# Loads of a query stage in another order: all x tiles and two weight chunks at once, eight halves of x in flight, key weights spread out

**Trace summary.** One profiled execution on the slowest core, in us unless ns is written; L12 is line 12 of the kernel. 1 busy time (PEld: TensorE's weight loads), 2 busy tenths in 40 slices (PEclk: granted clock), 3 DMA queues, 4 the chain that ended last, 5 costly groups with the idle time before them and its releaser, 6 DMA issues. The chain is left out here.

```text
span 3038.7 us, 44861 instructions; the slowest of 8 cores (3003.6 to 3038.7 us)
## 1 busy us (share of the span) xinstructions
PE 2488.4 (82%) x14640; PEld 1185.2 (39%) x14640; DVE 1296.9 (43%) x2565; ACT 1199.1 (39%) x1702; POOL 938.3 (31%) x1246
## 2 busy tenths in 40 slices
PE   2368589989989999404998888877999999999996
PEld 0134233434433333102776544343444444444442
DVE  4153344665758658591337852352212211211213
ACT  1201245656646666303778840242222222222223
POOL 1211132322210000001004632044545544554555
PEclk8688799999999999656999999998999999999998
DMA  5984457656453443008222249503363354355332
GB/s 108 187 137 90 116 150 180 164 159 181 117 122 91 101 81 74 26 0 253 96 94 96 100 121 240 96 1 70 58 99 67 56 87 80 56 81 86 56 56 111
DMA packets 180912, 314.85 MB, mean 104 GB/s; under 512 B 55760, under 2 KB 138064, under 8 KB 168784
## 3 DMA queue, kind: packets, MB, share of 16 engines
q0 software_dynamic: 65136, 141.63, 28.6%
q1 hardware_dynamic: 115552, 170.35, 17.6%
HBM read 396.30 MB, written 57.28 MB: 149 GB/s over the span
## 5 line engine op out<-in xcount | busy, mean ns | idle before, releaser
L2302 PE MATMUL bkT<-hmT,wu 128*128 128x512 bf16 x2048 | 447.0, 380 | 2.0 <-DVE hmT L2119 2.0
L1238 DVE TENSOR_SCALAR_CACHE_REDUCE junkI<-score,bis 128x512 uint8<-128x512 f32 (+7 forms) x144 | 376.1, 2612 | 27.3 <-POOL score L1128 11.4
L1944 POOL TENSOR_TENSOR x<-et,x 128x512 f32<-128x512 f32 x256 | 335.3, 1311 | 166.7 <-ACT et L137 166.7
L1342 PE MATMUL pmC<-wkd,xT 128*128 128x512 bf16 x1536 | 377.6, 390 | 3.9 <-ACT ki_tok L250 3.9
L1200 ACT ACTIVATE relu<-pz 128x1024 bf16<-128x1024 f32 x288 | 295.1, 1025 | 163.8 <-PE pz L1440 159.7
L1567 ACT ACTIVATE PT<-pS 128x1024 bf16<-128x1024 f32 (+3 forms) x352 | 295.8, 869 | 72.5 <-PE pS L1648 41.3
L2316 PE MATMUL bkF<-wd,aT 128*128 128x512 bf16 x1224 | 287.1, 384 | 22.3 <-POOL aT L1938 20.7
L2302 PEld LDWEIGHTS bkT<-hmT,wu 128*128 128x128 bf16 x2048 | 200.9, 98 | 245.4 <-issue 5.4
L2153 DVE TENSOR_TENSOR x<-bkF,x 128x512 f32<-128x512 f32 x153 | 105.7, 691 | 425.9 <-PE bkF L2316 425.8
L2019 ACT ACTIVATE rt<-bkT 128x512 f32<-128x512 f32 x128 | 76.6, 598 | 379.7 <-PE bkT L2302 379.7
L1938 POOL TENSOR_TENSOR aT<-rt 128x512 bf16<-128x512 f32 x128 | 132.9, 1038 | 282.0 <-ACT rt L2019 282.0
(11 more groups left out here) (249 smaller groups left out, 3231.8 us busy)
## 6 DMA issues: line engine op xcount, KB each, us to landing
xT<-xT POOLq DMA_DIRECT2D x64, 512.0 KB, 6.8
xk<-x_all SPq DMA_DIRECT2D x32, 1024.0 KB, 6.7
wu<-w_up POOLq DMA_DIRECT2D x16, 2048.0 KB, 19.0
wd<-w_down POOLq DMA_DIRECT2D x16, 2048.0 KB, 27.5
Vm_scr<-Vm_st SPq DMA_DIRECT2D x8, 1032.0 KB, 6.4
V<-Vm_scr SPq DMA_DIRECT2D x8, 1032.0 KB, 7.3
V<-Vd_scr SPq DMA_DIRECT2D x8, 1032.0 KB, 8.8
xh<-xq SPq DMA_DIRECT2D x16, 512.0 KB, 6.6
```

Of the source, the lines that this page charges most:

```text
L1238: dve.tensor_scalar(out=junk_t[:, 0:n], in0=sc[:, 0:n], scalar1=bs[:, 3:4], scalar2=0.0, op0=ALU.is_ge, op1=ALU.add, accum_out=bs[:, 4:5]) ...
L1342: i = pe.matmul(pc_r[m % 3][:, 0:n], lhsT=x[:, c, :], rhs=w[:, c, :], start=c == 0, stop=c == 15)
L1944: pool.tensor_tensor(out=xs, in0=et_r[e % 2][:], in1=xs, op=ALU.add).then_inc(p_dx, 1)
L2302: i = pe.matmul(pu_r[k % 3][:], lhsT=wu[:, c, fb * 128:(fb + 1) * 128], rhs=hmT[:, c, half * 512:(half + 1) * 512], start=c == 0, stop=c = ...
```

**Starting point.**

| what | value |
|---|---|
| median of 3 runs | 3309.28 us (3250.11 to 3415.88) |
| the profiled execution, its own time | 3040.27 us |
| its span, slowest core (core 3) | 3038.7 us |
| spans of the 8 cores | 3003.6 to 3038.7 us |
| TensorE (PE) busy, core 3 | 2488.4 us, 82% |
| VectorE (DVE), ScalarE (ACT), GpSimd (POOL) busy | 43%, 39%, 31% |
| mean granted TensorE clock, core 3 | 0.924 |
| DMA, mean over the span | 104 GB/s |

**Task.**

```
h = rmsnorm(x, g_mix)                     # x: (2, 4096, 2048) f32
c_q, c_kv, k_rope, q_d, k_d, v_d, q_idx, k_idx, w_idx = split(h @ w_in)
a  = mla_mixer(c_q, c_kv, k_rope, ...)    # q = rmsnorm(c_q) @ w_qb; kv = rmsnorm(c_kv) @ w_kvb
bb = dsa_mixer(q_d, k_d, v_d, q_idx, k_idx, w_idx, ...)
x  = x + concat(a, bb) @ w_out
x  = x + cross_attention(rmsnorm(x), rmsnorm(mem))
x  = x + relu(rmsnorm(x) @ w_up)**2 @ w_down
y  = rmsnorm(x)
```

**Modification.**

- POOL issues all eight xqT tiles and chunk 1 at the start; chunk 2 and wqb stay behind r_comp(3), chunk 3 behind r_comp(7), chunk 4 behind m = 15. ld_xq and ld_wc get a semaphore for each load.
- xh has eight buffers in place of two; they lie where wkd0 and wkd1 are loaded later.
- wk0 goes out after m = 11, wkd0 after m = 19, wkd1 after m = 23, wkv after m = 27.
- The x tiles 0 to 3 of the key stage are loaded in the query stage by SP (at m = 26, 29, 32, 35) into xk_q, squared by ScalarE (m = 28, 31, 34, 37) and turned into factors by POOL (m = 30, 33, 36, 39). The key stage starts with tile 4.

```
@@ buffers
+    def r_tile(pool, t):
+        pool.wait_ge(a_xk, t + 1)
+        pool.tensor_scalar(out=colx(1, t), in0=colx(0, t), scalar1=1.0 / D, scalar2=EPS, op0=ALU.mult, op1=ALU.add).then_inc(p_rk, 1)
+        pool.wait_ge(p_rk, 2 * t + 1)
+        pool.tensor_tensor(out=colx(2, t), in0=colx(1, t), in1=mhalf[:], op=ALU.pow).then_inc(p_rk, 1)
...
-    xh_r = [at("xh%d" % i, B + 512 + 4096 * i, [128, 1024], F32) for i in range(2)]
+    xh_r = [at("xh%d" % i, F0 + 12288 + 4096 * i, [128, 1024], F32) for i in range(8)]
+    xk_q = at("xkQ", B + 512, [128, D], F32)
@@ SP, query stage
                 for i in range(2 * NQ):
-                    if i >= 2:
-                        sp.wait_ge(a_xh, i - 1)
-                    sp.dma_start(out=xh_r[i % 2][:], in_=xq[...]).then_inc(ld_xh[i % 2], 16)
+                    if i >= 8:
+                        sp.wait_ge(a_xh, i - 7)
+                    sp.dma_start(out=xh_r[i % 8][:], in_=xq[...]).then_inc(ld_xh[i % 8], 16)
...
                 for m in range(8, 42):
+                    if m in (26, 29, 32, 35):
+                        t = (m - 26) // 3
+                        if t:
+                            sp.wait_ge(a_xk, t)
+                        sp.dma_start(out=xk_q[:], in_=x_all[t * 128:(t + 1) * 128, :]).then_inc(ld_xk, 16)
@@ POOL, query stage
                 xq_load(2)
                 xq_load(3)
+                for s in range(4, NQ):
+                    xq_load(s)
+                wq_load(1)
...
                 for s in range(NQ):
-                    if s < 4:
-                        pool.wait_ge(ld_xq[s], 16)
-                        xq_load(s + 4)
                     if s + 1 < NQ:
                         r_slot(s + 1)
                     r_comp(s)
                     if s == 3:
-                        wq_load(1)
                         pool.wait_ge(a_tab, 4)
                         wq_load(2)
...
                 pool.wait_ge(pe_q, 8)
                 wq_load(3)
-                pool.dma_start(out=wk0[:]..., in_=wk0_d).then_inc(ld_wk, 16)
...
                 for m in range(8, 16):
                     sums_i(m)
+                    if m == 11:
+                        pool.dma_start(out=wk0[:]..., in_=wk0_d).then_inc(ld_wk, 16)
                 pool.wait_ge(pe_q, 16)
                 wq_load(4)
-                pool.dma_start(out=wkd[0][:]..., in_=wkd_d[0]).then_inc(ld_wk, 16)
-                pool.dma_start(out=wkv[:]..., in_=w_kvb).then_inc(ld_wk, 16)
-                pool.dma_start(out=wkd[1][:]..., in_=wkd_d[1]).then_inc(ld_wk, 16)
...
                     sums_i(m)
+                    if m in (19, 23):
+                        k = (m - 19) // 4
+                        pool.dma_start(out=wkd[k][:]..., in_=wkd_d[k]).then_inc(ld_wk, 16)
+                    if m == 27:
+                        pool.dma_start(out=wkv[:]..., in_=w_kvb).then_inc(ld_wk, 16)
...
+                    if m in (30, 33, 36, 39):
+                        r_tile(pool, (m - 30) // 3)
@@ ScalarE, query stage
+                    if m in (28, 31, 34, 37):
+                        t = (m - 28) // 3
+                        act.wait_ge(ld_xk, 16 * (t + 1))
+                        act.activation(out=xk_q[:], in_=xk_q[:], func=AF.Square, accum_out=colx(0, t)).then_inc(a_xk, 1)
@@ key stage
-                x_load(0)
                 cs_load(0)
                 cs_load(1)
-                for t in range(1, 5):
-                    x_load(t)
+                x_load(4)
...
-                for t in range(4):
-                    r_tile(t)
...
-                for t in range(4):
-                    x_square(t)
```

More of the change, by code:

```diff
@@ L259, in build_program @@
         ld_const = sem("ld_const")
-        ld_xh = [sem("ld_xh0"), sem("ld_xh1")]
-        ld_xq = [sem("ld_xq%d" % s) for s in range(4)]
+        ld_xh = [sem("ld_xh%d" % i) for i in range(8)]
+        ld_xq = [sem("ld_xq%d" % s) for s in range(NQ)]
         ld_wq = [sem("ld_wq%d" % i) for i in range(4)]
+        ld_wc = [sem("ld_wc%d" % j) for j in range(1, 5)]
         ld_wqb = sem("ld_wqb")
@@ L371, in xq_load @@
                 def xq_load(s):
-                    pool.dma_start(out=xqT[:, s, :, :].rearrange("p c n -> p (c n)"), in_=xqT_d[s]).then_inc(ld_xq[s % 4], 16)
+                    pool.dma_start(out=xqT[:, s, :, :].rearrange("p c n -> p (c n)"), in_=xqT_d[s]).then_inc(ld_xq[s], 16)
                 def wq_load(j):
-                    pool.dma_start(out=wq_r[j % 3][:].rearrange("p c n -> p (c n)"), in_=wq_ch[j]).then_inc(ld_wq[j - 1], 16)
+                    pool.dma_start(out=wq_r[j % 3][:].rearrange("p c n -> p (c n)"), in_=wq_ch[j]).then_inc(ld_wc[j - 1], 16)
                 xq_load(0)
@@ L415, in _ @@
                 wq_load(3)
-                pool.dma_start(out=wk0[:].rearrange("p c n -> p (c n)"), in_=wk0_d).then_inc(ld_wk, 16)
                 def sums_i(m):
@@ L431, in _ @@
                     sums_i(m)
+                    if m == 11:
+                        pool.dma_start(out=wk0[:].rearrange("p c n -> p (c n)"), in_=wk0_d).then_inc(ld_wk, 16)
                 pool.wait_ge(pe_q, 16)
                 wq_load(4)
-                pool.dma_start(out=wkd[0][:].rearrange("p c n -> p (c n)"), in_=wkd_d[0]).then_inc(ld_wk, 16)
-                pool.dma_start(out=wkv[:].rearrange("p c n -> p (c n)"), in_=w_kvb).then_inc(ld_wk, 16)
-                pool.dma_start(out=wkd[1][:].rearrange("p c n -> p (c n)"), in_=wkd_d[1]).then_inc(ld_wk, 16)
                 for m in range(16, 40):
@@ L444, in _ @@
                     sums_i(m)
+                    if m in (19, 23):
+                        k = (m - 19) // 4
+                        pool.dma_start(out=wkd[k][:].rearrange("p c n -> p (c n)"), in_=wkd_d[k]).then_inc(ld_wk, 16)
+                    if m == 27:
+                        pool.dma_start(out=wkv[:].rearrange("p c n -> p (c n)"), in_=w_kvb).then_inc(ld_wk, 16)
                     if m == 31:
@@ L458, in sq_half @@
                 def sq_half(i):
-                    act.wait_ge(ld_xh[i % 2], 16 * (i // 2 + 1))
-                    act.activation(out=xh_r[i % 2][:], in_=xh_r[i % 2][:], func=AF.Square, accum_out=colq(i % 2, i // 2)).then_inc(a_xh, 1)
+                    act.wait_ge(ld_xh[i % 8], 16 * (i // 8 + 1))
+                    act.activation(out=xh_r[i % 8][:], in_=xh_r[i % 8][:], func=AF.Square, accum_out=colq(i % 2, i // 2)).then_inc(a_xh, 1)
                 table(0)
@@ L1048, in xT_next @@
                     xT_load(pool, i)
-                def r_tile(t):
-                    pool.wait_ge(a_xk, t + 1)
-                    pool.tensor_scalar(out=colx(1, t), in0=colx(0, t), scalar1=1.0 / D, scalar2=EPS, op0=ALU.mult, op1=ALU.add).then_inc(p_rk, 1)
-                    pool.wait_ge(p_rk, 2 * t + 1)
-                    pool.tensor_tensor(out=colx(2, t), in0=colx(1, t), in1=mhalf[:], op=ALU.pow).then_inc(p_rk, 1)
                 def r_comp(t):
@@ L1104, in _ @@
                                 if k is not None and g + 1 < NQ:
-                                    r_tile(4 * (g + 1) + k)
+                                    r_tile(pool, 4 * (g + 1) + k)
                     if T == NS1 - 7:
```

16 lines of the change are left out of this document (8 added, 8 removed).

**Predicted.** The prediction took waits for transfers in the query stage, with neither TensorE nor DMA full, as the bound. Its terms, 44 + 32.6 - 10 - 3 + 22 = 86 us, taken from a 3309.28 us median, gave 3223 us, range 3145 to 3300.

**Outcome.** New time over old: 0.9683, so faster.

The changed kernel takes 2945.38 us, the median of four runs (2938.33 to 2950.98). The ratio to the kernel before is 0.9683, with a 95% interval from 0.9653 to 0.9714: 96 us or 3.2% less (91 us by the difference of the two times). The profiled execution of the changed kernel took 2950.56 us, with spans from 2909.6 (core 1) to 2949.0 us (core 6). I read core 3, as before (span 2931.9 us, before 3038.7), and core 6 where it differs. Lines have moved by 10 to 26: main(m) is L675 now, the squares L481, the copies of cqT L602 and of qiT_st L582.

The account below looks back on a forecast made before the run.

Parts of the forecast that it names:

- What bounds, and the front: Query stage: waits on transfers bound it; earlier x halves start main(8) at 106 us, 44 us earlier (bounds 30 to 49).
- Rival A: Front: last x halves land behind chunk 2 and wqb, main(8) at 120, saving 72 us, 3237 us; chance 0.15.
- back to back after 67.6: Sign in the front: ScalarE squares xh2 to xh9 without waits once its last table ends at 67.6 us.
- Part 2, 32.6 saved: Query stage: spreading the key weight loads removes TensorE's 32.62 us stand behind the store of qiT_st.
- Part 2's own 10 us: Query stage: cost of store queues closed by each spread weight load, 10 us (bounds 0 to 35).
- part 3's 3 us of DMA time: Query stage: cost of 4 MB of early x tiles sharing DMA with stores, 3 us (bounds 0 to 8).
- Rival B: Query stage: windows of the spread weight loads cost 7 us each, 35 in all; saving 61 us, 3248; chance 0.18.
- Part 3, 22 us: Key stage: early factors remove TensorE's 23.62 us pause after the first macros, saving 22 us (bounds 18 to 23.6).
- The sum: Whole kernel: 44 + 32.6 - 10 - 3 + 22 = 86 us saved; bounds 38 to 105.
- shifted as a block: Sign after the query and key stages: everything later moves earlier as a whole, so the 86 us reach the end.
- rival C: Key stage: VectorE's mask search starts no earlier, so the 22 us go; saving 64 us, 3245; chance 0.08.
- Rival D: After 350 us: a lower granted TensorE clock (0.924 to 0.89) repays all 86 us, or makes it slower; chance 0.05.

Follow-up runs that it names:

- e9: Changed kernel with two halves of x in flight and xqT tiles 4 to 7 and chunk 1 issued late, as before: 2984.7 us.
- e6: Changed kernel with chunk 2 and wqb issued behind the sixth r_comp in place of the fourth: 2939.9 us.
- e2: Changed kernel with the key weights issued together again, wk0 behind chunk 3 and wkd0, wkv, wkd1 behind chunk 4: 2974.4 us.
- e1: Changed kernel with the key statistics (x tiles 0 to 3) loaded, squared and made into factors in the key stage again: 2963.3 us.
- e8: Changed kernel with wkd0 and wkd1 both issued at m = 19, one double window in place of two: 2957.9 us.

**Why the prediction came out as it did.**

- **What bounds, and the front.** Held. I had xh15 landed at 96 and main(8) at 106, 44 us earlier; core 3 squared it at 95.21 and started main(8) at 105.50, the median core at 101.7. e9 gives the front back at 45.8 us. Rival A was not all wrong: on cores 0 and 1 the last halves did fall behind chunk 2 (main(8) at 114.7 and 108.8), and e6 shows that as a race. It stayed short of 120.
- **The squares "back to back after 67.6".** Nearly: core 3 waited twice, 4.2 us in sum; core 0 waited 14.6 us for one of the last.
- **Part 2, 32.6 saved.** Held: the stall is gone from every core, and e2 brings it back at 31 to 33 us. The 36.5 us "behind one copy" are two waits, 32.6 and 3.9 us; the sum rightly used the first alone.
- **Part 2's own 10 us and part 3's 3 us of DMA time.** The 10 us were mis-sized, too dear; the 3 us were about right. From main(8) to the key stage core 3 fell from 199.7 to 172.7 us; less the 32.6 that leaves 5.6 us paid in place of 13. The pauses stand at one place above all (4.24 us at 147.6, in wk0's window, as I had said of wk0), chunk 4, wkd0 and wkd1 cost 0.4 us in sum behind qiT_st, and e1 prices the x tiles at some 4 us on other cores. How core 3's 5.6 us split between the two is known only roughly. Rival B, 7 us a window, is refuted; e8 shows at what length it would have been right.
- **Part 3, 22 us.** Held: 23.6 us on core 3, 21.7 to 25.4 in e1.
- **The sum.** 86 us forecast, 96 measured by the ratio (87 to 105 by its interval), 91 by the two times. On core 3 the terms came to 44.7 + 27.0 + 23.6 = 95.3 us at the fourth macro, where I had 44 + 19.6 + 22; some 11 us more came by the end of its span, which no experiment was made for. The median span of the eight cores fell by 93 us (3022.3 to 2929.0). One figure beside the sum is a slip: the prediction lets the query stage end at 276, and its own terms give 349.9 - 44 - 32.6 + 10 + 3 = 286 us for the start of the key stage; core 3 started it at 278.21.
- **Later stages "shifted as a block".** Held: the mask's wait is as long as before and 100.9 us earlier, and the rest of the span is 2627 to 2665 us in all kernels that keep part 3, whether their key stage starts at 267 or at 339. That refutes rival C.
- **Rival D.** Refuted: core 3's mean clock went from 0.924 to 0.940, not down, and 2300 to 2500 us is at 0.99 as before.
- **The predicted time.** The step that failed is the base, not the saving: "I take the 86 us in full from" the median of 3309 gave 3223 us, and the profile's own 2954 us lies 3.4 us from the changed kernel's profiled 2950.56. That it lies so near is in part luck: two cores of that execution had the clock of 0.81 (last section), and the two runs whose cores all had means of 0.938 or more took 2940.20 and 2938.33 us. I had the two bases 9% apart before me and put the range round the one that no trace stood behind; its lower end, 3145, lies over 100 us above both 3036.7 and 3040.27. The two chances of faster and same should have gone by the profile's 2.8% alone.

**What to carry to other kernels.**

A DMA engine that takes turns between queues by pieces makes a store of many small pieces wait for the whole of a load of few large ones; spread such loads so that each window is shorter than what the store buffers cover (here 13 us against 14 us of steps), and the windows cost little, while two in one cost 13 to 15 us. Before moving work off an idle stretch of an engine, look at the DMA share of that stretch and fill it with the transfers that are waited for later; here, with 0.96 to 0.97 over the first 100 us, earlier compute gave nothing. And where the parts of a change remove different waits on one path, undo each part alone: here they gave 39, 29 and 18 us, 86 of the 91 us of the whole.

**What the runs showed of the hardware that was not expected.**

**A third clock.** On cores 6 and 7 of the changed kernel's profile TensorE was never idle from 200 to 250 us and yet had a granted clock of 0.81, neither of the two levels of 1.2 and 2.4 GHz. Windows of core 6, then of core 3:

```profile
200.00:250.00 50.00, 50.00 (x219) 22.06 (x217) 14.05 (x57) 14.38 (x25) 6.15 (x20) 0.81 0.74 169
```

```profile
200.00:250.00 50.00, 46.47 (x242) 21.92 (x240) 12.26 (x50) 16.30 (x28) 10.06 (x29) 1.00 0.84 192
```

```profile
171.30 4.37 PE L675 MATMUL pmQ<-wq,xqT 128*128 128x512 bf16 x16
...
177.08 4.38 PE L675 MATMUL pmQ<-wq,xqT 128*128 128x512 bf16 x16
...
243.72 4.38 PE L675 MATMUL pmQ<-wq,xqT 128*128 128x512 bf16 x16
```

Each main took 4.37 or 4.38 us in place of 3.62, evenly, from 160 to 286 us; 21 of them make 16 us, and core 6, which is the slowest, starts its key stage at 296.24 us. Cores 2 and 3 of e1 read the same (0.81 and 4.38 us), and its cores 0 and 1 had that clock for up to 109 us at a time between 2828 and 2950 us; it was always a pair of neighbours, in these two of the fourteen profiles. The one other run of the changed kernel above 2950 us had its lowest mean clocks (0.931 and 0.934) on cores 2 and 3. The Trainium skill (TensorE: Matmul & The Clock Gate, "Part 1: The HAM clock gate") states that the gate grants the full or the half rate and nothing between, and, beside it, that a peak-current limit can take a whole die to 13/16 of the clock. The level agrees with that limit: 13/16 is 0.8125, and 3.62 us over 4.38 is 0.83. The whole die does not: from 200 to 250 us cores 4 and 5, of the same die as 6 and 7, read 0.97 and 1.00. What set it off on two cores no run here shows.

**An issue that stands still.** While long rows are queued it is SP's issuing itself that stops, not only the landing: one DMA_DIRECT2D of a qrT store, otherwise 0.51 us, took 34.17 us before, 34.30 in e2, 19.11 in e8, and 8.50 on core 6 of the changed kernel. SP's queue of core 3 before and of core 6 after:

```profile
202.68 34.17 SPq L343 DMA_DIRECT2D QrT_scr<-qrT_st  x1
```

```profile
177.61 8.50 SPq L360 DMA_DIRECT2D QrT_scr<-qrT_st  x1
...
190.10 0.51 SPq L360 DMA_DIRECT2D QrT_scr<-qrT_st  x1
```

So whatever SP would issue next stands behind it too: before, its next store went out at 236.94 us, when the 34.17 us were over.
